# Latent attention: outputs put off one turn, the last two head pairs summed in one pass, and the next norm's squares added on VectorE

### What does this kernel compute?

```python
def rmsnorm(x, g):
    y = xf * lax.rsqrt(jnp.mean(xf * xf, axis=-1, keepdims=True) + EPS)
    return (y * g).astype(x.dtype)

def mla_mixer(h, pos, w_in, q_norm_g, w_uq, kv_norm_g, w_ukv, w_out):
    ...                                # q, k, v of 16 heads, rope on 64 of 192 columns of q and k
    o = causal_block_attention(q, k, v).reshape(B, S, MLA_WIDTH)      # 512 x 2048
    return (o * jax.nn.silu(gate)) @ w_out                            # 2048 x 1024

for i in range(DEPTH):                 # pool, gdn, mla, pool
    h = rmsnorm(x, norm_g[i])
    ...
    x = x + y.astype(x.dtype)
```

### Which lines change?

Outputs of pairs 2 to 5 are done one place later. Turn 3 has none behind any more, and pairs 6 and 7 are left for the end: there each of the 8 tiles is one sum of four blocks (two of each pair), with weight slots of 4 blocks x 2 tiles in place of 2 x 4. VectorE thus adds 8 tiles where it added 16. The norm of the second pool layer is made with `summed` set: VectorE adds the squares of tiles 0 to 6 into `Rt`, and TensorE does two ones matmuls behind the first product in place of eight. The functions `norm` and `product` are as before.

```diff
-            nv = norm(n, param(f"norm_g{(0, 3)[l]}"))
+            nv = norm(n, param(f"norm_g{(0, 3)[l]}"), l == 1)
...
-            out_at[PAIRS - 1] = j
+            END = j
+
+            def end_at(m):
+                return (S, 0, END + m // 2, m % 2)
...
+            def end_pieces(pe):
+
+                hi, lo = ([t[:, h % 3, d, :] for h in (PAIRS - 2, PAIRS - 1) for d in range(2)] for t in (yh, yl))
+                ready = [ve.of(f"{h} y lo {d}") for h in (PAIRS - 2, PAIRS - 1) for d in range(2)]
+                for m in range(KD):
+                    product(pe, *end_at(m), hi, lo, ready)
+                    yield
...
-                for m, _ in enumerate(out_pieces(pe, PAIRS - 1)):
+                for m, _ in enumerate(end_pieces(pe)):
                     behind("tensor", pe, n, m)
...
                 for m in range(KD):
                     behind("scalar", act, n, m)
-                    if m % 4 == 3:
-                        used(act, out_at[PAIRS - 1] + m // 4)
+                    if m % 2:
+                        used(act, END + m // 2)
...
                 for m in range(KD):
                     behind("vector", dve, n, m)
-                    add_tile(dve, S, 0, out_at[PAIRS - 1] + m // 4, m % 4, m)
+                    add_tile(dve, *end_at(m), m)
...
-            x_ready.append([tile_taken(S, 0, out_at[PAIRS - 1] + m // 4, m % 4) for m in range(KD)])
+            x_ready.append([tile_taken(*end_at(m)) for m in range(KD)])
...
-MLA_FRONT = {1: 0, 3: 1, 5: 3, 7: 5}
-MLA_BEHIND = {3: 2, 5: 4, 7: 6}
+MLA_FRONT = {1: 0, 3: 1, 5: 2, 7: 4}
+MLA_BEHIND = {5: 3, 7: 5}
...
-    return items + o
+    return items + [(4, 2)] * 4
...
-        yield from outs(7)
+        yield from tiles(out[6 * 256:], 256)
```

### What did one profiled run look like?

How to read it: one execution, slowest core, us unless ns; L and a number is a source line. 1 busy time by engine, 2 the same in 40 slices (tenths; PEclk the granted TensorE clock), 3 DMA queues, 4 the chain that set the end, 5 groups by cost and what they waited for, 6 DMA issues and landing times.

```text
span 2635.7 us, 31980 instructions
## 1 busy us (share of the span) xinstructions
PE 2561.4 (97%) x12012; PEld 2015.1 (76%) x12012; DVE 1596.8 (61%) x2685; ACT 1026.1 (39%) x1601; POOL 1160.9 (44%) x1447
## 2 busy tenths in 40 slices
PE   7999998999999999999999999998999999999998
PEld 6888877888888767777777788886887776767776
DVE  4644665676676645444343555554988986266776
ACT  3222253444333444333333332224344667344442
POOL 4665632333333245333443355665454434433331
PEclk9999999999999999999999999999999999999999
DMA  3323211111111122222222122222222111221110
GB/s 128 104 96 104 94 64 43 62 65 57 56 65 51 47 97 74 77 71 78 78 71 74 64 97 96 88 96 97 83 94 87 65 48 56 91 73 60 65 59 38
DMA packets 58856, 198.62 MB, mean 75 GB/s; under 512 B 6992, under 2 KB 9552, under 8 KB 58704
## 3 DMA queue, kind: packets, MB, share of 16 engines
q1 hardware_dynamic: 55824, 192.90, 21.5%
q10 hardware_dynamic: 2880, 3.67, 0.5%
HBM read 192.09 MB, written 2.10 MB: 74 GB/s over the span
## 4 chain that ended last, share of the span: by engine, by line
PE 87%; DVE 7%; ACT 3%; issue 1%; DMA 1%; SPq 0%; DVEq 0%; ACTq 0%
PE psum L312 23%; PE psum L314 22%; PE psum L313 22%; PE psum L1744 3%; PE psum L2548 1%; PE psum L2533 1%; DVE psum L886 1%; PE psum L425 1%; PE psum L2551 1%; PE psum L2995 1%; PE psum L1750 1%; PE psum L2972 1%; PE psum L2524 1%; PE psum L2838 1%; PE psum L1852 1%
## 5 line engine op out<-in xcount | busy, mean ns | idle before, releaser
L293 POOL TENSOR_TENSOR wlo<-raw,whi 128x256 fp32r<-128x256 f32 x1436 | 1160.4, 839 | 1441.2 <-ACT whi L278 1440.8
L312 PE MATMUL psum<-xh,whi 128*128 128x512 f32 x1832 | 768.9, 420 | 15.7 <-DVE xl L406 8.5
L314 PE MATMUL psum<-xh,wlo 128*128 128x512 f32 x1832 | 719.1, 393 | 0.0
L313 PE MATMUL psum<-xl,whi 128*128 128x512 f32 x1832 | 718.1, 392 | 0.0
L278 ACT ACTIVATE whi<-raw 128x1024 fp32r<-128x1024 f32 (+1 forms) x367 | 379.0, 1037 | 829.4 <-PE psum L314 805.3
L312 PEld LDWEIGHTS psum<-xh,whi 128*128 128x128 f32 x1832 | 347.0, 189 | 99.8 <-issue 31.6
L313 PEld LDWEIGHTS psum<-xl,whi 128*128 128x128 f32 x1832 | 347.4, 190 | 74.4 <-issue 12.1
L314 PEld LDWEIGHTS psum<-xh,wlo 128*128 128x128 f32 x1832 | 345.8, 189 | 76.0
L484 DVE TENSOR_TENSOR xT<-psum,xT 128x512 f32<-128x512 f32 x248 | 165.9, 686 | 176.8 <-PE psum L314 176.7
L578 DVE TENSOR_TENSOR pool_u<-psum,R 128x512 f32<-128x512 f32 x32 | 22.1, 692 | 131.6 <-PE psum L314 131.6
L312 PE MATMUL psum<-pool_yh,whi 128*128 128x512 f32 x256 | 101.7, 397 | 0.0
(11 more groups left out here) (540 smaller groups left out, 4418.1 us busy)
## 6 DMA issues: line engine op xcount, KB each, us to landing
raw<-weights_dram SPq DMA_DIRECT2D x335, 512.0 KB, 3.2
raw<-weights_dram SPq DMA_DIRECT2D x32, 384.0 KB, 2.9
xin<-x_dram SPq DMA_DIRECT2D x4, 512.0 KB, 6.7
mla_xrot<-sq ACTq DMA_DIRECT2D x32, 64.0 KB, 2.0
out_dram<-y SPq DMA_DIRECT2D x4, 512.0 KB, 2.6
g_masks<-gdn_masks_dram ACTq DMA_DIRECT2D x1, 384.0 KB, 4.2
par<-params_dram SPq DMA_DIRECT2D x1, 326.5 KB, 3.0
mwork<-positions_dram ACTq DMA_DIRECT2D x1, 256.0 KB, 2.7
```

The source lines that it names most:

```text
L293: last = pool.tensor_tensor(wlo[:, q, part], raw[:, q, part], whi[:, q, part].bitcast(F32), ALU.subtract)
L312: pe.matmul(gbank(b), whi[:, q, c:c + P], h, start=k == 0, stop=False)
L313: pe.matmul(gbank(b), whi[:, q, c:c + P], l, start=False, stop=False)
L314: done = pe.matmul(gbank(b), wlo[:, q, c:c + P], h, start=False, stop=k == nk - 1)
```

### How fast was the old version?

| | |
|---|---|
| time, median of 3 runs | 2640.86 us |
| profiled execution, its time | 2637.46 us |
| profiled execution, its span | 2635.7 us |
| TensorE matmul busy | 2561.4 us (97%) |
| VectorE busy | 1596.8 us (61%) |
| GpSimd busy | 1160.9 us (44%) |
| ScalarE busy | 1026.1 us (39%) |
| chain that ended last, share of TensorE | 87% |
| chain, share of VectorE, of ScalarE | 7%, 3% |
| mean granted TensorE clock | 0.99 |

### What was predicted before the run?

TensorE was taken to bound the kernel where the change acts. From 2640.86 us, 5.2 us for six ones matmuls and 0.2 us for fewer waits between tiles were subtracted, giving 2635.5 us, range 2633.8 to 2637.8 us.

### Did it help?

Change in run time: -0.19%.

The kernel takes 2635.97 us (median of 22 runs, 2633.25 to 2639.89) against 2641.1 us for the kernel before (22 runs: 21 from 2639.98 to 2643.25, and a single slow one of 13846.65 us, which the ratio leaves out). The ratio is 0.9981, interval 0.9974 to 0.9987: faster by 0.19%, or 5.0 us (3.4 to 6.9). The spans of the profiled executions are 2632.5 us after and 2635.7 us before, 3.2 us apart and not 5, because the kernel after was already 1.8 us late (1063.10 against 1061.31) when it came to the part that the change moves.

What follows compares the result with a forecast made beforehand.

Steps and rivals of the forecast that it cites:

- the 0.2% bound: Whole kernel: forecast lies on the bound, 2635.58 us; chances faster 0.50, within 0.2% 0.46, slower 0.04.
- The price of a ones matmul, 0.86 us, six of them 5.2 us: Second pool layer's norm: six of eight ones matmuls leave TensorE's path, 0.86 us each, 5.2 us saved.
- 0.2 us gained by fewer tiles, and so fewer waits, at the end: Output tiles at the end: half as many may save a few tenths in waits between tiles, put at 0.2 us.
- No gap in turn 3, which loses 11 us of matmuls: Turn 3: becomes like turn 1, front output and none behind, so no gap expected though 48 matmuls go.
- VectorE 0.2 us a tile behind, 1.4 us in all, as its loop grows to near 3.0 us: Tiles at the end: added addition takes VectorE's loop from 2.29 to near 3.0 us, against 2.8 us of matmuls.
- The last low part still comes in time, so nothing is lost on it: First product: last low part comes about 4 us after the last output matmul, needed after 4.8 us; slack shrinks but holds.
- the slack before: Last low part in the trace before: taken as done at 1520.99 us and read at 1524.72 us.

### Why was the prediction right, and what in it was not?

The forecast was 2635.5 us, 5.4 us below the kernel before; 2635.97 us was measured, 5.0 us below it (3.4 to 6.9). That is 0.19%, just inside the 0.2% bound on which the forecast had placed itself, and the interval of 0.13 to 0.26% reaches to both sides of it. The main cause of the gain is what was named: six float32 ones matmuls leave TensorE, the engine that bounds the kernel there. With the squares back on TensorE and all else of the change kept, the kernel takes what it took before: ratio 1.0000, and the stage from the first scores to the second product of the next layer 462.83 us against 462.78 us. With the whole change it is 457.86 us.

- **The price of a ones matmul, 0.86 us, six of them 5.2 us: right.** With three quarters of GpSimd's splitting of two weight slots left out as well, which had slowed VectorE, the stage is 457.64 us, 5.14 us below before. A float32 matmul against an fp32r one is 0.86 to 0.23 us. The Trainium skill, page "FP8 and Floating Point Precision", section "TensorE Precision Notes", says that true FP32 takes four passes through the array; the trace is near that, with 3.7 fp32r steps for one, and 4.0 (1.70 to 0.43 us) where the granted clock was low.
- **0.2 us gained by fewer tiles, and so fewer waits, at the end: wrong.** The outputs put off and the sums over four blocks, without the squares on VectorE, moved the stage by +0.05 us. The forecast took a wait between tiles for a cost that no row had shown.
- **No gap in turn 3, which loses 11 us of matmuls: right.** TensorE was busy for all 56 us of that turn, and its waits in the whole stretch of the latent attention are the same as before, 4.4 us in sum.
- **VectorE 0.2 us a tile behind, 1.4 us in all, as its loop grows to near 3.0 us: wrong in kind and in size.** The undisturbed loop is 2.82 us, since consecutive VectorE operations start 0.60 to 0.67 us apart where their lengths are 0.69 and 0.75; it is 0.02 us slower than TensorE's tile of 2.80 us. What put VectorE behind is that two loops took 3.92 us, 1.1 us more each, because GpSimd split weights during them: operations of 0.69 and 0.75 us took 1.23 and 1.31 us. With three quarters of that splitting left out all loops were 2.82 us and the last low part came 2.2 us earlier: GpSimd's share alone was more than the 1.4 us forecast. The trace before had shown such an operation, the low part at 1513.14 us with 1.21 us, and the forecast passed it by.
- **The last low part still comes in time, so nothing is lost on it: it did not quite.** It was forecast about 4 us after the output matmuls, 0.8 us ahead of its need. It came 4.81 us after the first product's first matmul, 0.04 us later than it was due. TensorE lost 0.2 us on it: steps of 0.33 and 0.34 us where 0.23 is usual, and the difference between 457.86 and 457.64 us. That the cost stayed so small was luck: GpSimd's 2.2 us, which the forecast did not have, came out almost equal to the slack without it, 4.77 - 2.61 = 2.16 us (due 4.77 us after that first matmul, done at 2.61 us with the splitting cut). The forecast also misread the slack before. It named the matmul at 1524.72 us as the reader of the last low part; that matmul belongs to the second product. The last block of the first one starts at 1522.53 us, so with the low part done at 1520.99 the slack was 1.5 us, not 3.7. Two sums of ones matmuls between the blocks, 1.7 us, had made that slack, and they go with the change.
- **Why the outputs had to move.** The prediction did not say what the deferral is for. With the squares on VectorE and the outputs where they were, the kernel was slower than before by 0.22% (interval 0.13 to 0.31%), the stage by 5.26 us. Tiles of two blocks are done every 1.4 us, and VectorE needs 2.82 us for each; TensorE waited 6.3 us for low parts and PSUM banks, and its granted clock fell after them. Tiles of four blocks take TensorE 2.80 us, about as long as VectorE's loop: no gain of their own, but what lets the 5 us be had.

In all, -5.1 us from the ones matmuls and +0.2 us for the hitch give the 4.92 us of the traces, and 5.0 us (3.4 to 6.9) of the timed runs. What the medians have beyond that is inside their interval.

### What carries over to other kernels?

When work moves from the bounding engine to a helper, compare the helper's whole loop per tile, hand-overs included, with the bounding engine's time per tile: 2.82 us against 1.4 us lost 5 us here (2 of them with the clock that fell), against 2.80 us it won 5. Grouping tiles so that each takes longer cost nothing here (0.05 us) and was what made the move possible. Ask too which other engine works beside the helper: GpSimd's splitting made two of VectorE's loops 1.1 us longer. Look also at what the bounding engine loses as cover: matmuls taken out from between the blocks are slack taken from those who feed it, and a reader of a buffer has to be found by counting its matmuls, not by the tile's name.

### What did the runs show of the hardware?

- Two VectorE operations with both inputs in SBUF, an addition (0.69 us) and the low part (0.75 us), took 1.22 to 1.32 us beside a GpSimd subtraction in SBUF in the kernel after; the addition to x, one input from PSUM, takes 0.68 to 0.69 us whether GpSimd works or not. GpSimd's four pieces take 3.28 us there, and 2.83 us beside nothing but such an addition (at 1496.19 us in the run with the splitting cut). It is not always VectorE that pays: with the squares back on TensorE and all else of the change kept, two low parts within GpSimd's splitting took 0.75 us, and the GpSimd piece that began 0.06 or 0.07 us behind each took 1.27 us in place of 0.74. What decides which of the two pays is not shown. The Trainium skill, page "SBUF — State Buffer", section "Who interferes with whom", says that a VectorE instruction with two SBUF inputs contends with a GpSimd instruction that reads SBUF, and one with at most one SBUF input, outside the 2-port perf modes, does not. The traces agree on both counts.
- In the kernel with only the squares moved to VectorE, the mean granted clock was 1.00 from 1514 to 1518 us, where TensorE was busy for 3.21 of 4 us, 0.75 from 1518 to 1524 us, where it was busy for 2.46 of 6 us, and 0.55 in the 8 us behind, which is near the 1.2 GHz level of the two (1.2 and 2.4 GHz). Ones matmuls stood 1.70 us apart in place of 0.86. These 2 us came on top of the waits that stood ahead of them.
- The 22 executions of the kernel after go with the mean granted clock: 2633.50 to 2634.29 us in the four at 0.991, 2638.27 to 2638.87 us in the two at 0.986. That is as much as the whole change, so a single execution cannot judge it. The distance between two TensorE rows can: in two executions that were 5 us apart in total, one of them with GpSimd's splitting cut, the way from the first scores to the first product took 450.88 us both times.
